# Output projection stage: all tiles turned by DMA instead of the last ones by TensorE, twelve early up-projection units, weight loads held back

## The diff under test

All tiles go through `s3_xnT` (VectorE scales by the root and by `g_pre_mlp`, a DMA transposes); `s3_xn`, `s3_T` and `XN` go. The buffers `XNA`, `GPM` and `JUNK3` move to other places, and `GPM` is loaded one unit later. Twelve up units instead of eight run on tiles 0 to 3 before the others are read. The slots of `w_o` are freed after the third of them, and the next weight load, with those behind it in its queue, waits until the last transposing DMA has landed.

```diff
@@ -244,6 +244,7 @@
 
 NTILE_A = 8
 NTILE_B = 9
+NFIRST = 12
 JORDER = (0, 1, 2, 3, 4, 5, 6, 7)
 
 
@@ -402,10 +403,9 @@
         PSX = _view(AR, S0 + 12672, F32, [16, 23])
         QSX = _view(AR, S0 + 14144, F32, [16, 23])
         XT = [tmv(i * 4096, F32, [D]) for i in range(2)]
-        XN = [tmv(8192 + i * 2048, BF16, [D]) for i in range(2)] + [_view(AR, A_AP + 8 * TMAX, BF16, [D])]
-        GPM = _view(AR, 0, F32, [D])
-        XNA = [_view(AR, 4096 + i * 2048, BF16, [D]) for i in range(4)]
-        JUNK3 = _view(AR, 16384, BF16, [D])
+        XNA = [_view(AR, A_PL + i * 2048, BF16, [D]) for i in range(4)]
+        GPM = _view(AR, A_PL + 8192, F32, [D])
+        JUNK3 = tmv(8192, BF16, [D])
         XN0 = [_view(AR, A_MG + i * 2048, BF16, [D]) for i in range(2)]
         JUNK = tmv(12288, BF16, [D])
         RL = [tmv(14336 + i * 2048, F32, [512]) for i in range(3)]
@@ -820,7 +820,7 @@
                     if mi == 3:
                         for i in range(5, NT):
                             P.dma("sp", x1[:, i, :], tin[i], "x%d" % i, name="xload")
-                if mi == 4:
+                if mi == 5:
                     P.dma("sp", GPM, bass.AP(g_pre_mlp.tensor, 0, [[0, 128], [1, D]]), "gpm", name="gpm")
 
             for mi in range(6):
@@ -870,8 +870,6 @@
                 if i == 4:
                     order = [(nh, k) for nh in range(2) for k in JORDER[:-1]] + [(nh, JORDER[-1]) for nh in range(2)]
                 for nh, k in order:
-                    if i >= 8 and (nh, k) == (1, JORDER[0]):
-                        s3_T(i - 4)
                     P.mm(PS[:, b + nh, :], mgT[:, k, i * 128:(i + 1) * 128],
                          W.rhs((ps_i, "o", nh * 4 + k // 2))[:, k % 2, :], start=(k == JORDER[0]),
                          stop=(k == JORDER[-1]))
@@ -896,17 +894,11 @@
                 c = s3_cols(h + 2) + 1
                 rstd(STT_[:, c:c + 1])
 
-            def s3_xn(h):
-                c = s3_cols(h + 2) + 1
-                P.act(XN[h % 3], x1[:, h, :], AF.Identity, scale=STT_[:, c:c + 1], name="xn")
-
             def s3_xnT(h):
                 c = s3_cols(h + 2) + 1
-                P.stt("dve", XNA[h], x1[:, h, :], STT_[:, c:c + 1], GPM, ALU.mult, ALU.mult, name="xn")
-                P.dma("sp", hT[:, :, h * 128:(h + 1) * 128], XNA[h], "tr%d" % h, name="h2T", transpose=True)
-
-            def s3_T(i):
-                transposes(XN[i % 3], hT, i * 128, C_GPL)
+                xn = XNA[h % 4]
+                P.stt("dve", xn, x1[:, h, :], STT_[:, c:c + 1], GPM, ALU.mult, ALU.mult, name="xn")
+                return P.dma("sp", hT[:, :, h * 128:(h + 1) * 128], xn, "tr%d" % h, name="h2T", transpose=True)
 
             def s4_first(f):
                 s4_unit(f, tgs[0])
@@ -938,36 +930,28 @@
             for i in range(4, NT):
                 s3_mm(i)
                 s3_mix(i, 2 if i >= 6 else 1)
-                if i >= 6:
-                    s3_xn(i - 2)
                 if i >= 5:
                     s3_sq(i - 1)
+                if i >= 6:
+                    s3_xnT(i - 2)
+            s3_root(NT - 2)
+            s4_first(0)
+            s4_post()
+            s3_xnT(NT - 2)
+            s3_sq(NT - 1)
+            s3_root(NT - 1)
+            gates[W.plan[W.nxt]] = [s3_xnT(NT - 1)]
+            s4_first(1)
+            s4_first(2)
+            s4_post()
             for k in range(8):
                 W.free((ps_i, "o", k))
-            s3_T(NT - 4)
-            s3_root(NT - 2)
-            s4_first(0)
-            s4_first(1)
-            s4_post()
-            s3_T(NT - 3)
-            s3_xn(NT - 2)
-            s3_sq(NT - 1)
-            s3_root(NT - 1)
-            s4_first(2)
-            s4_first(3)
-            s4_post()
-            s3_T(NT - 2)
-            s3_xn(NT - 1)
-            s4_first(4)
-            s4_first(5)
-            s4_post()
-            s3_T(NT - 1)
-            for f in range(6, 8):
+            for f in range(3, NFIRST):
                 s4_first(f)
                 s4_post()
             for f in range(32):
                 for seg in tgs:
-                    if not (f < 8 and seg[0] == 0):
+                    if not (f < NFIRST and seg[0] == 0):
                         s4_unit(f, seg)
                         s4_post()
                 W.free((ps_i, "up", f))
```

## The computation

```python
    merged = gates[..., :D_MODEL] * ya + gates[..., D_MODEL:] * yb
    x = x + rmsnorm(merged @ w_o, g_post_mix)        # D_MODEL = 1024
    h2 = rmsnorm(x, g_pre_mlp)
    f = jnp.square(jax.nn.relu(h2 @ w_up)) @ w_down   # D_FF = 4096
    x = x + rmsnorm(f, g_post_mlp)
```

## Where the time went without the edit

| quantity | value |
|---|---|
| time, median of 3 runs | 992.9 us (992.67 to 993.95) |
| the profiled execution: its time, its span on the slowest core | 991.17 us, 990.1 us |
| TensorE matmuls busy (PE) | 975.2 us, 98% |
| VectorE busy (DVE) | 475.2 us, 48% |
| ScalarE busy (ACT) | 321.4 us, 32% |
| GpSimd busy (POOL) | 230.7 us, 23% |
| granted TensorE clock, mean of each core | 0.999 to 1.0 |
| TensorE's waits for other engines | 9.4 us: 4.1 for the identity, 1.7 + 1.6 + 1.0 + 1.0 + 1.0 for others |

### One profiled run, no edit

How to read it: one execution, slowest core, us unless ns; L and a number is a source line. 1 busy time by engine, 2 the same in 40 slices (tenths; PEclk the granted TensorE clock), 3 DMA queues, 4 the chain that set the end, 5 groups by cost and what they waited for, 6 DMA issues and landing times.

```text
span 990.1 us, 16342 instructions; the slowest of 8 cores (987.9 to 990.1 us)
## 1 busy us (share of the span) xinstructions
PE 975.2 (98%) x5381; PEld 479.8 (48%) x5381; DVE 475.2 (48%) x864; ACT 321.4 (32%) x641; POOL 230.7 (23%) x363
## 2 busy tenths in 40 slices
PE   7999999999999999999999999999999999999997
PEld 7544444444444444444445545554545555544444
DVE  3767855336543431233668886533565443301413
ACT  4522232236633332301333224222674333201111
POOL 7111211115421132032213242110552111120110
PEclk9999999999999999999999999999999999999999
DMA  9999999994582239589745354962339322241332
GB/s 209 183 164 147 126 149 128 128 150 86 105 144 77 83 88 232 172 221 159 191 84 79 51 85 72 273 110 42 45 64 149 77 74 64 76 126 34 97 117 86
DMA packets 55931, 117.51 MB, mean 119 GB/s; under 512 B 15656, under 2 KB 18088, under 8 KB 55592
## 3 DMA queue, kind: packets, MB, share of 16 engines
q0 software_dynamic: 40272, 91.51, 53.6%
q1 hardware_dynamic: 15288, 24.65, 8.2%
q10 hardware_dynamic: 288, 0.30, 0.1%
HBM read 165.84 MB, written 18.49 MB: 186 GB/s over the span
## 4 chain that ended last, share of the span: by engine, by line
PE 96%; ACT 1%; issue 1%; DVE 1%; DMA 1%; POOL 0%; DVEq 0%; ACTq 0%; POOLq 0%
PE PS L135 95%; PE PS L139 1%; ACT AR L152 1%; DMA AR<-x_p 1%; ACT TM L152 0%; POOL AR L155 0%; ACT STAT L152 0%; DVE AR L165 0%; DVE STAT L449 0%; DVE TM L165 0%; DVE AR L155 0%; DVE AR L160 0%; DVEq L220 0%; ACTq L220 0%; DVE STAT L1102 0%
## 5 line engine op out<-in xcount | busy, mean ns | idle before, releaser
L135 PE MATMUL PS<-AR,WS 128*128 128x512 bf16 (+1 forms) x3664 | 656.8, 340 | 1.7 <-DVE STAT L449 1.6
L135 PEld LDWEIGHTS PS<-AR,WS 128*128 128x128 bf16 x3664 | 321.4, 98 | 327.9 <-issue 3.5
L135 PE MATMUL PS<-WS,AR 128*128 128x512 bf16 (+2 forms) x1392 | 294.8, 374 | 0.0
L152 ACT ACTIVATE TM<-PS 128x512 f32<-128x512 f32 (+2 forms) x235 | 123.2, 538 | 338.1 <-PE PS L135 335.3
L135 PEld LDWEIGHTS PS<-WS,AR 128*128 128x128 bf16 x1392 | 134.7, 98 | 158.1 <-issue 0.2
L155 DVE TENSOR_TENSOR AR<-TM 128x512 bf16<-128x512 f32 (+1 forms) x200 | 121.0, 620 | 133.5 <-ACT TM L152 128.9
L126 POOL DMA_DIRECT2D WS<-wd_bf x96 | 51.6, 538 | 265.9 <-PE PS L135 259.3
L126 POOL DMA_DIRECT2D WS<-w_in x96 | 51.9, 548 | 167.8 <-PE PS L135 166.0
L152 ACT ACTIVATE TM<-PS,CS 128x512 f32<-128x512 f32 (+1 forms) x80 | 49.2, 623 | 122.5 <-PE PS L135 114.1
L155 DVE TENSOR_TENSOR TM<-PS,TM 128x512 f32<-128x512 f32 (+1 forms) x40 | 24.4, 610 | 91.7 <-PE PS L135 91.7
L155 DVE TENSOR_TENSOR AR<-PS,TM 128x512 f32<-128x512 f32 (+1 forms) x80 | 48.3, 610 | 31.0 <-PE PS L135 21.8
(11 more groups left out here) (67 smaller groups left out, 335.1 us busy)
## 6 DMA issues: line engine op xcount, KB each, us to landing
WS<-w_in POOLq DMA_DIRECT2D x96, 256.0 KB, 8.4
WS<-wd_bf POOLq DMA_DIRECT2D x96, 256.0 KB, 3.0
WS<-w_up POOLq DMA_DIRECT2D x64, 256.0 KB, 7.5
wd_bf<-w_dn POOLq DMA_DIRECT2D x8, 1024.0 KB, 38.8
y_p<-AR SPq DMA_DIRECT2D x15, 512.0 KB, 4.2
AR<-x_p SPq DMA_DIRECT2D x9, 512.0 KB, 14.8
WS<-w_oc POOLq DMA_DIRECT2D x16, 256.0 KB, 15.5
WS<-w_o POOLq DMA_DIRECT2D x16, 256.0 KB, 26.6
```

Source lines behind the costliest of these rows:

```text
L135: return self.add("pe", lambda e: e.matmul(out, lhsT, rhs, start=start, stop=stop), reads=[lhsT, rhs], writes=[out], signal=sig, name="mm")
L152: return self.add("act", lambda e: e.activation(out, in_, func, **kw), reads=rd, writes=wr, name=name)
```

## On the chip

Run time went down by 0.64%.

The kernel takes 986.69 us with the change (median of 4 runs, 985.69 to 986.93), against 993.03 us before, timed in the same set of runs: ratio 0.9936, 95% interval 0.9923 to 0.9948. It is faster, by 6.3 us. In a later set of runs it was 983.25 against 991.05 us, ratio 0.9923 (0.9905 to 0.9941). Runs in which the cores of one die ran for long at a lower clock are left out of every median here (five from the experiments on, the longest 1151 us).

A forecast was written before the change was run, and what follows sets the result against it. TensorE was taken to bound the kernel, so removing 72 transposes with their wait and breaks comes off the end: 3.0 + 2.6 + 0.4 = 6.0 us, giving 987.0 us, range 985.5 to 989.5.

The forecast's parts named there:

- The sum: Time off TensorE's queue in both passes: 3.0 + 2.6 + 0.4 = 6.0 us gained.
- The two terms: Gains behind the output projection: 3.0 us in the first pass; 2.6 plus 0.4 for tile 8's transposes in the second.
- VectorE trades an evacuation for a scaling, ScalarE loses work: Added work on the other engines is off the path; no size given.
- the last transposed tile is down 4 us before it is needed: Second pass: last tile lands at about 749 us, twelve up units last to 753.6, so 4 us to spare.
- holding the weight loads costs nothing: Holding the next weight loads is free, as fourteen slices of w_up are in their slots already.
- The strongest way to the other side: DMA transposes queue, last lands 15 us after issue; TensorE idles some 5 us each pass, 997 us; slower overall 0.04.

## Review

### Why the prediction was right

**The sum held: 6.0 us forecast, 6.66 us measured in the changed stretches.** The forecast said that TensorE alone sets the end, so that what leaves its queue comes off the time. The profile of before bears it out: the chain that ended last was its matmuls for 95% of the span, and it ran without a break up to its own transposes. The main cause of the gain is that 72 transposes left its queue, 4.02 us, with the waits and breaks around them, 2.6 us. On every one of eight cores, the time from the fifth tile's output projection to the first down matmul fell from 127.60 to 124.32 us in the first pass and from 145.45 to 142.07 in the second. With 72 transposes put back that nobody reads and that wait for nothing, the stretches took 126.11 and 144.30 us and the kernel 987.2 instead of 983.25: 4.02 us of the gain are the transposes' own time, nine groups of eight at 0.44 to 0.45 us. The rest is in the profile of before as it stands: by the starts of its rows TensorE stood 1.5 us in the first pass and 1.15 in the second before and behind its first groups of transposes, 1.03 and 0.58 us of it recorded as waits for ScalarE.

**The two terms were a little small.** The forecast had 3.0 us for the first pass and 2.6 + 0.4 for the second, measured were 3.28 and 3.38. Both come from taking rows by their durations, which include the draining of the last matmul. It priced a matmul at 11.17 / 51 = 0.219 us, and by the starts of rows it is 0.2158, 0.15 us less for the 48 of a pass; and it let the two gaps begin some 0.17 us late, at the ends of the rows before them. By starts alone the same rows give 3.28 and, with 0.45 for the ninth tile's transposes, 3.37 us.

**"VectorE trades an evacuation for a scaling, ScalarE loses work" held.** ScalarE is 9.3 us less busy, VectorE 2.4 us more, and no new wait of TensorE appeared about the changed stage.

**That the last transposed tile is down 4 us before it is needed held, but only because of the hold.** It had landed by 266.0 and 747.2 us, 5.3 and 5.0 us before TensorE's twelve early units were through. In the second pass that is the ninth tile; the first unit behind the early ones reads tiles 4 to 7 alone, so the room there is larger still. The forecast took 4.9 us to land from the tiles that were turned by DMA before, where 3.1 were measured for the last, and said that holding the weight loads costs nothing. That is true, and it missed what the hold is for. With the hold alone taken out the kernel takes 1001.3 us, 10 us more than before the change: eight weight loads fill the DMA engines, the last two transposes take 15.5 and 16.4 us to land instead of 3.1, TensorE waits 6.5 and 6.8 us on one core, and behind each of them its granted clock is 0.50, which costs 2.5 us more in the first pass. With eight early units and no hold it takes 1015.1 us. So the change has three parts that only work together: the DMA transposes bring 6.66 us, the hold keeps 18 us from being lost (1001.3 against 983.25), and the four more early units keep 2 us (985.4 with eight and the hold). The Trainium skill, in "DMA: Bandwidth & Descriptors", section "Issuing engines are not separate DMA queues", says that DMAs of all issuing engines end on the same 16 DMA engines and interleave; landings of 15.5 and 16.4 against 3.1 us agree. Of the clock, the Trainium skill, in "TensorE: Matmul & The Clock Gate", section "What's actually happening", says that the gate opens by how busy the array has been; the 0.50 after an idle time of 6.5 us agrees.

**The strongest way to the other side had the right size and the wrong cause.** It had the last transpose landing 15 us after its issue because the transposes queue behind each other, with 997 us. With the loads held this did not happen: the last was down 3.9 us after its scaling ended (262.15 to 266.02 us). Weight loads beside them do delay them: without the hold the last transpose landed 15.5 us after its issue, the wait was 6.5 us where some 5 had been named, and that run came to 1001.3 us.

**The predicted time fits partly by chance.** 987.0 us was forecast, 6.0 below the 992.9 of before, and 986.7 measured. In the profiled execution of that result six of eight cores lost 2.0 to 2.6 us between the passes, at a lower granted clock (0.93 from 600 to 640 us on two of them, 0.97 on four) and far from the change. The runs of before in that set took 993.03 us, where its profiled execution, with a clock of 0.999 to 1.0, took 991.17; they left no clocks, so it is not shown whether they lost time in the same way. In a later set with a clock of 0.998 to 1.0 on all cores the same change gained 7.8 us, 991.05 to 983.25. Of these, 6.66 us are the stretches, some 0.4 us lie behind the last stretch, and no run explains them; the rest, 0.7 us, is within how far the slowest core trails the others (in the profile of before it began the output projection 1.5 us later than most). So the sum of the forecast is borne out by the stretches; that the two times agree to 0.3 us is luck.

### What to carry to other kernels

When one engine bounds the kernel and runs without a break, moving work off its queue pays its queue time, here 0.44 us for eight transposes, plus the waits of every handoff, here another two thirds of that; read both between the starts of rows, not from durations. Transposes by DMA take that price off TensorE only if they land before they are needed: give the bound engine independent work for longer than the landing takes, and keep large loads that are not urgent out of the DMA engines until then. A wait that stops a prefetch may look like a cost in the diff; see what the prefetch would share its engines with, and how many buffers are already full.

### What the runs showed of the hardware that was not expected

- A DMA transpose of a tile (128 x 1024, bf16) that was issued among eight 256 KB weight loads took 15.5 to 16.4 us to land instead of 3.1, five times as long. The median over four transposes, 10.1 us, hides this: the two issued ahead of the loads took 3.0 and 4.8 us.
- A wait of 6.5 us cost TensorE 9.0 us: from 276.3 to 281.0 us its granted clock was 0.50. A wait of 1.7 us (eight early units with the hold) cost 1.9 us, so it had no such price. Between these two waits nothing was measured.
- Eight TensorE transposes cost its queue 0.44 us, 0.055 each, though each row lasts 0.22 us or more. The Trainium skill, in "VectorE: DVE Perf Modes", section "The three transpose paths", has 390 ns for one and 1309 ns for one by DMA. The first is not the price in a full queue, which is what a change of this kind gets back; for the second, the eight blocks of a tile took 3.1 us in one DMA.
- Stages of the same work repeat to 0.03 us over eight cores and two chips as long as the clock is whole (124.31 to 124.32 us for the first changed stretch), so an effect of 0.2 us can be read from them where whole times vary by 1 us.
- VectorE's square of a 128x512 tile, 0.69 us otherwise, took 2.77 us in core 0 of the changed kernel when it began while GpSimd was adding a tile, and that addition took 3.20 instead of 2.35 us. The square ended 0.55 us after the addition did (740.56 and 740.01 us):

```profile
737.79 2.77 DVE L155 TENSOR_TENSOR AR<-TM 128x512 bf16<-128x512 f32 x1
```

```profile
736.81 3.20 POOL L155 TENSOR_TENSOR AR<-AR,TM 128x1024 f32<-128x1024 f32 x1 [1.53 <-DVE TM L165]
```

  It cost nothing here, as TensorE did not wait for either; no run tested what slows them.
